# Diagonals of 84 expert pairs made on ACT instead of DVE, in a fused attention and PEER kernel

## What was changed

For a pair whose place is in a ranking (R or T), and that is not one of the last 94, ACT makes the diagonals right behind the pair's gelu: it first multiplies each gelu by `gw` into a small tile `picked`, waits for itself, waits for the buffer of diagonals, and copies the identity scaled by `picked`. It signals `act_diag_ready`; PE waits for that or for `diag_ready`, by the pair's number among those of its kind. DVE leaves these diagonals out and keeps only a wait that protects the ring `dots`. The layout gives 84 such pairs.

```diff
+ACT_STAGES = ("R", "T")
...
+def stage_of(c):
+    return next(p[0] for p in BEFORE if SINCE[p] <= c + 0.999 < BEFORE[p])
+
+ACT_DIAG = [c < NT * PAIRS * (STEPS - 1) + LAST_RANK and stage_of(c) in ACT_STAGES for c in range(NT * PAIRS * STEPS)]
+DIAG_NO = [ACT_DIAG[:c + 1].count(ACT_DIAG[c]) for c in range(NT * PAIRS * STEPS)]
...
+        picked = sb("picked", [P, QS, 2])
...
+        act_diag_ready = sem("act_diag_ready")
...
-                pe.wait_ge(diag_ready, c + 1)
+                pe.wait_ge(act_diag_ready if ACT_DIAG[c] else diag_ready, DIAG_NO[c])
...
             def gelu(c):
                 act.wait_ge(dot_done, 2 * c + 2)
                 act.activation(acts[:, c % QS, :], dots[:, c % QS, :], ACT.Gelu).then_inc(gelu_done, 1)
+                if not ACT_DIAG[c]:
+                    return
+                tile = c // PAIRS
+                at = 2 * (c % PAIRS)
+                act.wait_ge(route_done, tile + 1)
+                act.wait_ge(gelu_done, c + 1)
+                for j in range(2):
+                    ins = act.activation(picked[:, c % QS, j:j + 1], acts[:, c % QS, j:j + 1], ACT.Copy, scale=gw[:, tile % NT, at + j:at + j + 1])
+                after(ins)
+                if c >= DIAGS:
+                    act.wait_ge(rows_added, c - DIAGS + 1)
+                for j in range(2):
+                    ins = act.activation(diag[:, c % DIAGS, j, :], ident2, ACT.Copy, scale=picked[:, c % QS, j:j + 1])
+                ins.then_inc(act_diag_ready, 1)
...
             def weigh(c):
+                if ACT_DIAG[c]:
+                    if c + 1 >= QS:
+                        dve.wait_ge(gelu_done, c + 2 - QS)
+                    return
                 dve.wait_ge(gelu_done, c + 1)
```

## What the kernel has to compute

```python
def block(xb):                                   # _peer, 128 tokens
    q = (xb @ w_q).reshape(T, H, 2, PEER_QDIM // 2)
    s = jnp.einsum('thpc,pnc->thpn', q, sub_keys)
    top_s, top_i = lax.top_k(s, K)
    cand_s = top_s[:, :, 0, :, None] + top_s[:, :, 1, None, :]
    ...
    best_s, best_j = lax.top_k(cand_s.reshape(T, H, K * K), K)
    idx = jnp.take_along_axis(cand_i.reshape(T, H, K * K), best_j, axis=-1)
    g = jax.nn.softmax(best_s, axis=-1)
    u, v = expert_u[idx], expert_v[idx]
    act = jax.nn.gelu(jnp.einsum('thkd,td->thk', u, xb), approximate=False)
    return jnp.einsum('thk,thkd->td', g * act, v)
```

## Baseline

| what | value |
|---|---|
| median of 3 runs | 3601.62 us (3601.35 to 3609.33) |
| the profiled execution, its time and its span | 3602.45 us, 3600.6 us |
| mean granted clock of TensorE | 0.888 |
| busy, share of the span | PE 79%, DVE 61%, ACT 20%, POOL 32% |
| DMA, mean over the span | 362 GB/s |

### Its profile

The page is one execution under the profiler, slowest core; times in us unless marked ns, Lnnn a source line. Parts: engine busy times, 40 slices in busy tenths (PEclk is TensorE's granted clock), DMA queues, the critical chain, the costliest instruction groups (busy, mean ns, idle before and its releaser), DMA issues. The chain is left out here.

```text
span 3600.6 us, 31968 instructions
## 1 busy us (share of the span) xinstructions
PE 2831.7 (79%) x11208; PEld 1443.4 (40%) x11208; DVE 2212.0 (61%) x5620; ACT 705.7 (20%) x1269; POOL 1153.2 (32%) x1036
## 2 busy tenths in 40 slices
PE   8889867789999857799988857898988844555555
PEld 3568632245646313355645313344654511111111
DVE  1231277775545886875545797875554698666665
ACT  2220112532111113621111113541111100000000
POOL 0000013443333333433323333443432344444442
PEclk9999988899999979899999978999999967777777
DMA  5324559999999989999999999999999989999998
GB/s 170 106 94 152 171 191 399 377 424 398 418 402 410 386 330 371 416 399 408 418 424 377 378 376 362 427 424 424 419 425 397 426 331 397 427 426 421 427 426 332
DMA packets 212016, 1304.05 MB, mean 362 GB/s; under 512 B 25216, under 2 KB 25744, under 8 KB 80272
## 3 DMA queue, kind: packets, MB, share of 16 engines
q0 software_dynamic: 148608, 1078.00, 72.8%
q1 hardware_dynamic: 63248, 224.01, 17.0%
HBM read 1288.28 MB, written 13.63 MB: 362 GB/s over the span
## 5 line engine op out<-in xcount | busy, mean ns | idle before, releaser
L660 POOL DMA_INDIRECT rowbuf<-in_peer_uv,idx x884 | 991.3, 1121 | 2183.2 <-PE acc L958 1516.6
L958 PE MATMUL acc<-rowbuf,diag 128*64 128x512 f32 x3536 | 1058.8, 694 | 416.6 <-DVE diag L1670 408.4
L1660 DVE CUSTOM_DVE_ANT_0 rowbuf<-rowbuf,xr 128x1024 f32<-128x1024 f32 x884 | 1057.7, 1221 | 261.6 <-DMA rowbuf<-in_peer_uv,idx 261.2
L958 PEld LDWEIGHTS acc<-rowbuf,diag 128*64 128x64 f32 x3536 | 258.4, 152 | 1023.6 <-DVE diag L1670 564.8
L1240 ACT ACTIVATE acts<-dots 128x2 f32<-128x2 f32 x512 | 104.1, 203 | 2147.7 <-DVE dots L1660 2105.9
L1670 DVE TENSOR_SCALAR diag<-consts,acts,gw 128x64 f32<-128x64 f32 x1024 | 288.3, 345 | 281.5 <-ACT acts L1240 122.5
L709 PE MATMUL bank<-xnT,W 128*128 128x256 f32 x1600 | 366.4, 385 | 0.0
L695 PE MATMUL bank<-W,xnT 128*128 128x512 f32 x736 | 338.7, 610 | 0.5 <-ACT kv L1013 0.5
L709 PEld LDWEIGHTS bank<-xnT,W 128*128 128x128 f32 x1600 | 301.4, 192 | 85.2 <-issue 46.2
L709 PE MATMUL bank<-arena,W 128*128 128x256 f32 x1024 | 245.1, 398 | 30.6 <-DMA W<-in_w_blocks 29.5
L958 PE MATMUL acc<-kv,diag 128*64 128x512 f32 x440 | 199.4, 772 | 71.2 <-DVE diag L1670 71.2
(11 more groups left out here) (198 smaller groups left out, 2394.5 us busy)
## 6 DMA issues: line engine op xcount, KB each, us to landing
W<-in_w_blocks SPq DMA_DIRECT2D x360, 512.0 KB, 7.8
rowbuf<-in_peer_uv,idx POOLq DMA_INDIRECT x884, 13.2
xs<-in_x SPq DMA_DIRECT2D x16, 512.0 KB, 7.6
xr<-x SPq DMA_DIRECT2D x32, 256.0 KB, 9.8
out_y<-xs SPq DMA_DIRECT2D x8, 512.0 KB, 7.9
x<-arena SPq DMA_DIRECT2D x8, 512.0 KB, 19.6
out_y<-xr POOLq DMA_DIRECT2D x8, 512.0 KB, 17.1
xs<-memory SPq DMA_DIRECT2D x3, 1024.0 KB, 10.2
```

The lines of the kernel that those rows point to most:

```text
L660: pool.indirect_dma_start(rows[SLOT[g]], None, a["peer_uv"], bass.IndirectOffsetOnAxis(ap=idx[:, at // NB, at % NB:at % NB + 1], axis=0)). ...
L958: mm = pe.matmul(acc[HP * j:HP * (j + 1), h * HALF:(h + 1) * HALF], diag[:, c % DIAGS, j, :], v[:, D + h * HALF:D + (h + 1) * HALF], start ...
L1660: dve.tensor_tensor_reduce(out=u, in0=u, in1=xr[:, t, j, :], scale=1.0, scalar=0.0, op0=ALU.mult, op1=ALU.add, accum_out=dots[:, c % QS, j ...
```

## Timing with the edit

New time over old: 0.990, so faster.

The changed kernel takes 3566.94 us (median of 6 runs, 3559.42 to 3574.51) against 3603.85 us (3601.35 to 3609.33) for the kernel before beside it: 36.9 us less, ratio 0.990 with an interval of 0.989 to 0.9911. Its profiled execution took 3569.82 us, with a span of 3568.0 us and a mean granted clock of 0.893.

A forecast was written before the change was run, and what follows sets the result against it. DVE was taken to bound the kernel where the change acts, the gathers just outside. Ranking terms of about 11 + 11 + 12 = 34 us, less a third, left 24 us: 3578 us, range 3556 to 3601.

The forecast's parts named there:

- the bound: Where the change acts, DVE binds, busy 150.28 of 180, 108.07 of 120 and 111.41 of 120 us; just outside, the gathers.
- The early diagonals: Pairs behind ranking work get their diagonals earlier than before, so row buffers come free sooner; no size given.
- what a pair is worth: DVE time saved per moved pair: 0.82 us directly following another, 0.54 behind ranking work; about 0.7 times 84, 59 us.
- The share that would be lost: A third of 34 us lost where gathers or PE's order hold already and at the stretches' ends; 24 us left.
- The first ranking: Eight of the 84 pairs lie there; the sum of 11 + 11 + 12 us gives it no term.
- The last ranking: 44 pairs there, but only the part until DMA is saturated again counts: about 12 us.
- ACT's price: Two small ACTIVATEs, a wait, two wider ones, each about 0.2 us: about 1.2 us from dots to diagonals.
- The way to the other side: ACT waits for PE, delaying next step's copies; if PE waits for these, rankings lengthen, 3615 us; chance of slower 0.08.

## Looking back

### Why the prediction was right, and what it mis-sized

The prediction gave 3578 us, 24 us less than before, from DVE relieved in the rankings; measured were 3566.94 us, 36.9 us less. The direction and the bound were right; the sizes of the terms were not. Cut at the same pairs, the traces have four rankings: the first near 525 us (pairs 0 to 6), the second near 1225 to 1435 us (pairs 108 to 140), the third near 2050 to 2215 us (235 to 262) and the fourth near 2870 to 3120 us (372 to 418).

**The main cause.** The time came from DVE in the rankings, both its work and its waits for ACT's gelus. With DVE again waiting for the gelus and doing the same operations into a spare tile, while ACT's early diagonals stayed, the kernel took 3597.0 us: 30 of the 37 us were lost. With the operations put back but not the waits it took 3579.8 us. So the operations are worth about 13 us and the waits about 17; the last 7 us stand in dense step 3 in that kernel's trace (604.8 us against 613.9 before), and their cause is not shown. The early diagonals, which the prediction counted as a help, did not by themselves shorten a ranking: with them, but DVE's work and waits put back, the second and third took 212.9 and 164.6 us, and 213.0 and 165.5 before. When ACT made them late, with DVE relieved, the two rankings were 6.4 us longer in its trace than in the changed kernel's, and the whole kernel took 3570.7 us, no clear difference from 3566.9.

**The term that was mis-sized: what a pair is worth.** The prediction took 0.54 us for a pair behind ranking work and 0.82 us for one that directly follows another, from two places in one chain, and about 11 us for each of rankings 2 and 3. They gave 15.7 and 13.7 us. It had missed two waits of DVE, 6.63 us at pair 111 and 3.54 us at pair 238, each near the start of a ranking. At pair 111, in the kernel before:

```profile
1245.27 1.02 ACT L1013 ACTIVATE kv<-bank 128x1024 f32<-128x1024 f32 x1 [8.34 <-PE bank L695]
1246.19 0.20 ACT L1240 ACTIVATE acts<-dots 128x2 f32<-128x2 f32 x1
...
1246.42 0.54 DVE L1670 TENSOR_SCALAR diag<-consts,acts,gw 128x64 f32<-128x64 f32 x2 [6.63 <-ACT acts L1240]
```

The gelu of each stood in ACT's order behind the copy of V, which waited for PE's projection (ACT idle 8.34 us ahead of the first of the two copies). Giving ACT the diagonals took DVE's need for this gelu away, and DVE ran on. With only these 2 of the 84 pairs moved, the kernel took 3591.7 us against 3606.5 beside it. With only these two waits put back into the changed kernel, the two rankings were 10.1 us longer; with only these two pairs moved, they were 7.3 us shorter, so the shares depend on what else is there. Of the 29.4 us in rankings 2 and 3, counted back from the changed kernel, these waits are 10.1; the operations are 11.5 (5.8 and 5.7 us when put back); the remaining 7.8 us are in part the short waits of 0.27 us before 11 of the pairs, 3 us, and in part not attributed.

**The share that would be lost.** The terms, about 11 us for each of rankings 2 and 3 and 12 for the fourth, made 34 us, and a third was taken off for places where gathers or PE hold already. Rankings 2 and 3 lost nothing and gave more than their terms. That the sum of 34 us comes near the measured rankings (29.4 + 4.5 us) is luck: the terms of rankings 2 and 3 were too small by 7 us and that of the fourth too large by as much. The first ranking had no term, for which no reason was given; up to pair 108 the changed kernel was 0.6 us shorter. That rankings 2 and 3 are bound by DVE was right, as they went back to their old lengths once DVE's work and waits were put back. The DMA share of ranking 2 rose from 0.91 over its 213 us to 0.97 over 197 us. The two stretches, before and after:

```profile
1224.00:1437.00 213.00, 147.73 (x490) 55.05 (x490) 164.28 (x436) 53.80 (x97) 75.18 (x67) 0.86 0.91 359
```

```profile
1225.00:1422.00 197.00, 143.62 (x489) 55.06 (x489) 156.75 (x406) 69.59 (x157) 76.20 (x67) 0.87 0.97 389
```

**The last ranking.** The prediction cut its pairs off where DMA is saturated and counted 12 us. The cut was right: leaving all pairs from 384 on to DVE gave 3566.7 us, no different from 3566.9. The size was too large: 6.7 us came in the first part (pairs 372 to 390), of which 2.2 us were given back in the second (390 to 418). The layout has 7, 15, 16 and 46 pairs in the four rankings, where it counted 8, 16, 16 and 44.

**ACT's price.** From gelu to the second diagonal ACT took 1.40 us (1238.52 to 1239.92), not 1.2: a diagonal of 128 x 64 on ACT takes 342 ns and a product of 128 x 1 takes 288 ns, not the 0.2 us of the gelu. This agrees with the Trainium skill, "ScalarE: Activation LUTs", section "What ACT_TABLE_LOAD costs": 186 ns and 0.833 ns for each element of a row, and about 93 ns more for a scale read from a [128, 1] tile, which makes an estimate of 332 and 280 ns. ACT had room for it, busy 38.42 of 148 us even in its fullest stretch of the last ranking; what 0.2 us less would bring was not tested.

**The way to the other side.** The prediction feared that ACT, standing in its order until PE has added an earlier pair, would hold up its copies for the next step. No diagonal of ACT waited in the trace (the list of idle times is empty), so nothing behind it was held up by such a wait:

```profile
L1265 ACT ACTIVATE diag<-consts,picked x168: 331/342/350, 528.4 to 3089.3; 128x64 f32<-128x64 f32 x168
its engine sat idle before it (us, times) until:
who waited for it (us, times):
  PEld acc L970: 276.1, 71
```

**What stays open.** The parts do not add up in the whole time: the two pairs alone bring 14.8 us, yet with the two waits put back into the changed kernel only 1 to 3 us are lost, though its rankings lose 10.1. The dense stages give the difference back, and why was not settled; single runs of one kernel also spread over 15 us (3559.42 to 3574.51).

### What to carry to other kernels

Before moving work between engines, list each wait of the bound engine one by one, not as a group: a mean of 0.44 us (122.5 us in 279 waits for the gelu) hid two of 6.63 and 3.54 us in the very stage that mattered. Where the bound engine waits for a short result of an in-order helper, look at what stands ahead of that result in the helper's order; handing the helper the next operation too can pay for the wait rather than the work. And count only the pieces that lie where that engine is the bound: here 34 of the 84 pairs brought nothing, standing where the gathers hold.

### What the runs showed that had not been expected

Dense step 3, whose code is the same in all these kernels, took 613.9 us in the profile of the kernel before, 608.1 to 611.2 us in five others and 604.7 and 604.8 us in two: the one with the waits at pairs 111 and 238 put back, and the one where DVE still does the 84 pairs' work into a spare tile. One piece of it is pairs 160 to 180. The kernel before, and then the kernel where DVE still does it:

```profile
1541.60:1663.50 121.90, 112.89 (x576) 60.81 (x575) 77.75 (x157) 33.42 (x51) 42.69 (x39) 0.94 0.98 394
```

```profile
1546.70:1666.10 119.40, 110.39 (x576) 60.13 (x575) 77.78 (x157) 33.19 (x51) 43.84 (x39) 0.97 0.99 402
```

With 576 matmuls in both, the mean granted clock was 0.97 instead of 0.94 and the stretch 2.5 us shorter. A larger piece, pairs 200 to 220, is not the clock in the main: it took 147.3 us before and 140.4 us where DVE still does the work, with the clock at 0.91 and 0.93, and PE was busy only 1.3 us less (125.14 and 123.83 us). The changed kernel took 144.6 us there. The kernel before has the same waits in its ranking as these two kernels and yet the longest dense step 3, so the waits don't explain it; this is an observation from single profiles.
